# An eleven-place weight ring with places taken from x's low part, and the last head's K and V multiplied as a pair

**Profiler page.** How to read it: one execution, slowest core, us unless ns; L and a number is a source line. 1 busy time by engine, 2 the same in 40 slices (tenths; PEclk the granted TensorE clock), 3 DMA queues, 4 the chain that set the end, 5 groups by cost and what they waited for, 6 DMA issues and landing times.

```text
span 906.5 us, 10189 instructions; the slowest of 8 cores (899.3 to 906.5 us)
## 1 busy us (share of the span) xinstructions
PE 842.3 (93%) x3878; PEld 566.0 (62%) x3878; DVE 700.7 (77%) x760; ACT 580.9 (64%) x634; POOL 123.5 (14%) x117
## 2 busy tenths in 40 slices
PE   2988999999999999999989999999999999999988
PEld 1887447677878777776655666555555555555554
DVE  5897897687544455449778999888798987988988
ACT  6464785785443233438687788777677787777775
POOL 4654872201111111100000000000000000000000
PEclk9999999999999999999989999999999999999999
DMA  8883998122233234519999999999999999999994
GB/s 254 286 289 128 313 318 208 64 94 64 106 110 100 71 108 138 213 52 314 333 341 337 328 342 336 339 328 341 332 341 335 338 338 343 332 338 334 339 336 169
DMA packets 34796, 229.56 MB, mean 253 GB/s; under 512 B 4836, under 2 KB 5372, under 8 KB 8052
## 3 DMA queue, kind: packets, MB, share of 16 engines
q1 hardware_dynamic: 32364, 223.97, 73.8%
q0 software_dynamic: 2384, 4.94, 2.4%
HBM read 227.37 MB, written 3.00 MB: 254 GB/s over the span
## 4 chain that ended last, share of the span: by engine, by line
PE 40%; DMA 27%; DVE 18%; ACT 10%; issue 6%; SPq 0%; ACTq 0%; DVEq 0%
DMA w_raw<-in_w_down 17%; DVE w_low L1236 9%; PE part L789 8%; PE part L790 8%; PE part L795 7%; DMA w_raw<-in_w_up 7%; ACT w_high L934 6%; DVE conv L1516 2%; PE mean L841 2%; PE part L841 2%; PE mean L845 1%; PE part L845 1%; PE score_pair L891 1%; PE score_pair L895 1%; PE score_pair L890 1%
## 5 line engine op out<-in xcount | busy, mean ns | idle before, releaser
L1236 DVE TENSOR_TENSOR w_low<-w_raw,w_high 128x2048 fp32r<-128x2048 f32 x204 | 472.0, 2324 | 82.0 <-ACT w_high L934 80.3
L934 ACT CAST w_high<-w_raw 128x2048 fp32r<-128x2048 f32 x204 | 387.0, 1906 | 129.1 <-DMA w_raw<-in_w_up 53.4
L789 PE MATMUL part<-x_h,w_high 128*128 128x512 f32 x320 | 133.7, 418 | 0.4 <-ACT w_high L934 0.4
L790 PE MATMUL part<-x_l,w_high 128*128 128x512 f32 x320 | 125.6, 392 | 0.0
L795 PE MATMUL part<-x_h,w_low 128*128 128x512 f32 x320 | 80.2, 397 | 0.0
L890 PE MATMUL turned_bank<-w_high,x_h 128*72 128x512 f32 x192 | 76.6, 399 | 0.1
L891 PE MATMUL turned_bank<-w_high,x_l 128*72 128x512 f32 x192 | 76.3, 397 | 0.0
L890 PE MATMUL score_pair<-w_high,x_h 128*72 128x512 f32 x192 | 75.9, 396 | 0.0
L891 PE MATMUL score_pair<-w_high,x_l 128*72 128x512 f32 x192 | 75.6, 394 | 0.0
L789 PEld LDWEIGHTS part<-x_h,w_high 128*128 128x128 f32 x320 | 60.6, 189 | 17.2 <-issue 4.3
L790 PEld LDWEIGHTS part<-x_l,w_high 128*128 128x128 f32 x320 | 60.6, 189 | 16.0 <-issue 4.1
(11 more groups left out here) (244 smaller groups left out, 1261.0 us busy)
## 6 DMA issues: line engine op xcount, KB each, us to landing
w_raw<-in_w_up SPq DMA_DIRECT2D x96, 1024.0 KB, 22.0
w_raw<-in_w_down SPq DMA_DIRECT2D x48, 1024.0 KB, 21.7
w_raw<-in_w_in SPq DMA_DIRECT2D x20, 1024.0 KB, 4.9
w_raw<-in_w_wide SPq DMA_DIRECT2D x16, 1024.0 KB, 7.5
w_raw<-in_w_out SPq DMA_DIRECT2D x16, 1024.0 KB, 14.8
w_raw<-in_w_mem SPq DMA_DIRECT2D x8, 1024.0 KB, 10.7
x<-in_xT SPq DMA_DIRECT2D x4, 1024.0 KB, 16.5
mem<-in_memT SPq DMA_DIRECT2D x4, 512.0 KB, 11.0
```

The lines of the kernel that those rows point to most:

```text
L789: mm(out, w_h[:, w], high[:, k, :], start=k == 0, stop=False)
L790: mm(out, w_h[:, w], low[:, k, :], start=False, stop=False)
L934: nc.scalar.copy(high_of(c)[:], raw_of(c)[:]).then_inc(tile_high, 1)
L1236: vec.tensor_tensor(low_of(c)[:], raw_of(c)[:], high_of(c)[:].bitcast(F32), ALU.subtract).then_inc(tile_low, 1)
```

**Timings so far.**

- time of the kernel, median of 3 runs: 901.67 us (899.57 to 902.15)
- the profiled execution: 908.3 us
- its span on the slowest core (8 cores: 899.3 to 906.5): 906.5 us
- TensorE products, busy share: 93%
- VectorE, ScalarE, GpSimd, busy share: 77%, 64%, 14%
- bytes by DMA, mean rate over the span: 229.56 MB, 253 GB/s
- time of the load queue's packets, share of 16 DMA engines' span: 73.8%
- chain that ended last, by engine: TensorE 40%, DMA 27%, VectorE 18%, ScalarE 10%

**Task.**

```python
z = rmsnorm(x, g_attn) @ w_in                    # q_a | k_a | v_a | q_m | x_b | g_b
o_a = attn_a(norm(q_a), norm(k_a), v_a)          # 8 heads x 128, band of 9 chunks, bias by distance
o_m = softmax_attend(norm(q_m), mem_k, mem_v)    # 4 heads x 128, 256 memory tokens
o_b = rg_lru(causal_dwconv(x_b)) * gelu(g_b)     # width 512
x = x + concat(o_a, o_m, o_b) @ w_out            # 2048 x 2048
up = causal_dwconv(rmsnorm(x, g_ffn) @ w_up)     # 2048 x 12288
val, gate = split(up)
x = x + (gelu(gate) * val) @ w_down              # 6144 x 2048
```

**Patch.** Two units and the places change; no product, copy or split is added or dropped.

- There are eleven places from tile 44 on. Place 9 is room of its own (`open_room`), place 10 lies over the row buffers of the q, the memory mask and the recurrence's input, which are done with early (`IN_ROWS`). Places 6 and 7 now lie over the first two quarters of x's low part; x_raw, par_f, up_rows and gate_act lie over the other two. Tiles 44 to 54 go to places 4, 5, 8, 9, 10, 0, 1, 6, 7, 2, 3.
- k_a and v_a of head 7 are one unit, `last_units`: first both tiles' products with w_high, then both tiles' products with w_low. x's low part is used by the former alone. At each quarter of V's high products TensorE counts up `x_low_used`; places 6 and 7 wait for its first two counts, x_raw and par_f for the fourth, and so do the w_high copies of tiles 44 and 45.
- The evacuations of both units follow the split of tile 44. K's norm of head 7 moves into the output product: mean ahead of tile 45 (in score_pair, where it had a bank of the mean), root after the copy of tile 46, reciprocal after the split of tile 47. Job 11 moves with it: scores from ahead of tile 44 to ahead of 48, probabilities from 49 to 52, values from 52 to 55.
- The squares of the sum go to up_rows in place of z_rows_sq.

```diff
-RAW_F, HIGH_F = 9, 4
-RAW_TURN = [RAW_X, RAW_X + 1, RAW_X + 4] + list(range(RAW_X)) + [RAW_X + 2, RAW_X + 3]
+RAW_F, HIGH_F = 11, 4
+IN_MEM, IN_X_LOW, IN_GATES, IN_OPEN, IN_ROWS = (4, 5), (6, 7), 8, 9, 10
+RAW_TURN = list(IN_MEM) + [IN_GATES, IN_OPEN, IN_ROWS, 0, 1] + list(IN_X_LOW) + [2, 3]
+QUARTER = KT // 4
...
                 def load(c):
-                    if c in FROM_MEMORY:
...
+                    place = RAW[c]
+                    if c == FIRST_IN.get(place):
+                        if place in IN_MEM:
+                            sp.wait_ge(turn_ready, TURN["values", HM - 1] + 1)
+                            sp.wait_ge(mem_stored, 2 * 16)
+                        elif place in IN_X_LOW:
+                            sp.wait_ge(x_low_used, IN_X_LOW.index(place) + 1)
+                        elif place == IN_GATES:
+                            sp.wait_ge(mean_ready, MEAN[RT - 1, 1] + 1)
+                        elif place == IN_ROWS:
+                            sp.wait_ge(logits_ready, HM)
+                            sp.wait_ge(conv_ready, RT)
+                            sp.wait_ge(turn_ready, TURN["rows", U["q_a", 1]] + 1)
+                        elif place < RAW_X:
+                            sp.wait_ge(tile_used, RAW_BEFORE[c] + 1)
...
-                    if c == TILES_X + RAW_X + 1:
-                        sp.wait_ge(tile_used, TILES_X)
+                    if c == FIRST_IN[IN_X_LOW[1]]:
+                        sp.wait_ge(x_low_used, 4)
                         sp.dma_start(x_raw[:], x_own).then_inc(own_in, 16)
...
                 def norm_mean(u):
                     pe.wait_ge(z_squared, N_OF[u] + 1)
-                    begin_mean(u)
+                    if u == LAST_K:
+                        pe.wait_ge(logits_ready, JOBS - 1)
+                    else:
+                        begin_mean(u)
...
+                def last_units():
+                    for u in (LAST_K, LAST_K + 1):
+                        c, out = FIRST_TILE[u], part_banks[u % 2][:]
+                        pe.wait_ge(tile_high, c + 1)
+                        begin_part(u)
+                        for k in range(KT):
+                            if u == LAST_K and k % 4 == 0:
+                                beside(u, k // 4)
+                            if u == LAST_K and k == 8:
+                                turn_unit(u - 1)
+                            if u == LAST_K + 1 and k % 8 == 0:
+                                beside(LAST_K, 4 + k // 8)
+                            w = slice(k * P, (k + 1) * P)
+                            mm(out, w_high[HIGH[c]][:, w], x_h[:, k, :], start=k == 0, stop=False)
+                            ins = mm(out, w_high[HIGH[c]][:, w], x_l[:, k, :], start=False, stop=False)
+                            if u == LAST_K + 1 and k % QUARTER == QUARTER - 1:
+                                ins.then_inc(x_low_used, 1)
+                    for u in (LAST_K, LAST_K + 1):
+                        c, out = FIRST_TILE[u], part_banks[u % 2][:]
+                        pe.wait_ge(tile_low, c + 1)
+                        for k in range(KT):
+                            ins = mm(out, w_low[RAW[c]][:, k * P:(k + 1) * P], x_h[:, k, :], start=False, stop=k == KT - 1)
+                        ins.then_inc(tile_used, 1)
...
                 for n, k in enumerate(OUT_ORDER):
-                    beside(U_OUT, {5: 4, 8: 5}.get(n))
+                    beside(U_OUT, {4: 0, 8: 4, 11: 5}.get(n))
                     if n == 1:
+                        norm_mean(LAST_K)
                         turn_unit(U_OUT - 1)
...
-                    if HIGH_BEFORE[c] is not None:
+                    if c in (TILES_X, TILES_X + 1):
+                        act.wait_ge(x_low_used, 4)
+                    elif HIGH_BEFORE[c] is not None:
...
-                for n in range(1, AHEAD):
+                for n in range(AHEAD):
                     split(TILES_X + n)
+                norm_square(LAST_K)
                 for n in range(KT):
                     split(TILES_X + n + AHEAD)
-                    if n == 1:
+                    if n == 0:
+                        norm_root(LAST_K)
+                    elif n == 3:
                         exps(JOB_AT[U_OUT])
...
-                evacuate(U_OUT - 1)
-                for n in range(1, AHEAD):
-                    split(TILES_X + n)
+                split(TILES_X)
+                evacuate(LAST_K)
+                evacuate(LAST_K + 1)
+                split(TILES_X + 1)
                 for n in range(KT):
                     split(TILES_X + n + AHEAD)
-                    if n == 0:
-                        logits(JOB_AT[U_OUT])
-                    elif n == 1:
+                    if n == 1:
+                        norm_unit(LAST_K)
                         turned(U_OUT - 1)
                     elif n == 3:
+                        logits(JOB_AT[U_OUT])
+                    elif n == 5:
                         probs(JOB_AT[U_OUT])
...
```

More of the change, by code:

```diff
@@ L108 @@
 MEAN = {what: n for n, what in enumerate(MEANS)}
+LAST_K = U["k_a", HA - 1]
+assert MEANS[-1] == LAST_K and LAST_K == U_OUT - 2
 TURNS = ([("rows", u) for u, (kind, _, _) in enumerate(UNITS) if kind in BY_ROW]
@@ L163 @@
 RAW_BEFORE = [before(RAW, c) for c in range(N_TILES)]
-FROM_MEMORY = range(TILES_X, TILES_X + 2)
-FROM_GATES = TILES_X + 2
+FIRST_IN = {place: TILES_X + n for n, place in enumerate(RAW_TURN)}
 HIGH_BEFORE = [before(HIGH, c) for c in range(N_TILES)]
@@ L221, in encoder @@
         z_work = sb("z_work", [P, SLOTS])
+        rows_at = here()
         z_rows = sb("z_rows", [ROWS, WIDE])
         z_rows_sq = sb("z_rows_sq", [ROWS, WIDE])
+        masked_m = sb("masked_m", [ROWS, KEYS_M])
+        xb = sb("xb", [P, XB])
+        assert here() - rows_at >= 4 * TILE
+        open_at = here()
+        sb("open_room", [P, TILE])
         rows_inv = sb("rows_inv", [ROWS, TILES_4])
@@ L273, in encoder @@
         mem_h = place.take("mem_h", [P, KT, N_MEM], F32R)
-        place = Place(x_high_at, 8 * KT * SLOTS)
+        x_low_places = [x_low_at + 4 * n * TILE for n in range(2)]
+        place = Place(x_low_at + 2 * 4 * TILE, 2 * 4 * TILE)
+        x_raw = place.take("x_raw", [ROWS, D])
+        par_f = place.take("par_f", [P, N_PAR_F])
+        up_rows = place.take("up_rows", [ROWS, 2, WIDE])
+        gate_act = place.take("gate_act", [P, TILES_4, OUT])
+        place = Place(x_high_at, 4 * KT * SLOTS)
         spare = []
-        for n in range(RAW_F - RAW_X - 3 + HIGH_F - HIGH_X):
+        for n in range(HIGH_F - HIGH_X):
             place.take(f"spare{n}", [P, TILE])
             spare.append(place.last)
-        raw_places = [raw_at + 4 * n * TILE for n in range(RAW_X)] + [mem_k_at, mem_v_at] + spare[:2] + [gates_at]
-        high_places = [high_at + 4 * n * TILE for n in range(HIGH_X)] + spare[2:]
+        x1 = place.take("x1", [ROWS, D])
+        conv = place.take("conv", [P, 2, TILES_4, OUT])
+        ff_h, ff_l = ([place.take(f"{name}{n}", [P, TILES_4, ROWS], F32R) for n in range(2)] for name in ("ff_h", "ff_l"))
+        raw_places = [raw_at + 4 * n * TILE for n in range(RAW_X)] + [mem_k_at, mem_v_at] + x_low_places + [
+            gates_at, open_at, rows_at]
+        high_places = [high_at + 4 * n * TILE for n in range(HIGH_X)] + spare
         w_raw = [over(f"w_raw{n}", [P, TILE], a) for n, a in enumerate(raw_places)]
@@ L285, in encoder @@
         w_high = [over(f"w_high{n}", [P, TILE], a, F32R) for n, a in enumerate(high_places)]
-        x_raw = place.take("x_raw", [ROWS, D])
-        x1 = place.take("x1", [ROWS, D])
-        par_f = place.take("par_f", [P, N_PAR_F])
-        up_rows = place.take("up_rows", [ROWS, 2, WIDE])
-        conv = place.take("conv", [P, 2, TILES_4, OUT])
-        gate_act = place.take("gate_act", [P, TILES_4, OUT])
-        ff_h, ff_l = ([place.take(f"{name}{n}", [P, TILES_4, ROWS], F32R) for n in range(2)] for name in ("ff_h", "ff_l"))
         place = Place(rec_at, 4 * 6 * SLOTS)
@@ L318, in encoder @@
         tile_used = sem("tile_used")
+        x_low_used = sem("x_low_used")
         params_in = sem("params_in")
@@ L428, in mean_bank @@
         def mean_bank(what):
+            if what == LAST_K:
+                return score_pair
             return mean_banks[MEAN[what] % 2]
@@ L836, in gather @@
                             if c == TILES_X and rows is high and n == 0:
[L837 removed]
+                                pe.wait_ge(mean_read, len(MEANS) - 1)
                                 pe.wait_ge(part_read, PART[U_OUT - 2, "part"] + 1)
@@ L848, in _ @@
                 pe.wait_ge(consts, 1)
-                for u in range(U_OUT):
+                for u in range(LAST_K):
                     (rows_unit if UNITS[u][0] in BY_ROW else columns_unit)(u)
-                beside(U_OUT, 0)
+                last_units()
                 for n, k in enumerate(OUT_ORDER):
-                    beside(U_OUT, {5: 4, 8: 5}.get(n))
```

(4 more changed lines are left out.)

15 lines of the change are left out of this document (4 added, 11 removed).

**Forecast.** Bytes were taken to bound the tail from about 600 us, products the part up to the output product's end. Load 71 landing 14.2 us earlier, less 0 to 1 for the queue, gave 14: 901.67 to 888, range 882 to 896.

**After the run.** Run time went down by 1.1%.

The changed kernel takes 891.33 us (median of four, 890.84 to 892.03) against 901.32 (899.57 to 902.15): a ratio of 0.9892 with a 95% interval of 0.9875 to 0.9909. That is 10 us less; forecast were 14, to 888. Two repetitions, beside fresh runs of the kernel before, gave 0.9892 (0.9872 to 0.9912) and 0.9881 (0.9868 to 0.9894).

The account below looks back on a forecast made before the run.

Parts of the forecast that it names:

- Bytes bind the tail: Tail from about 600 us: loads at 3.11 us each set the pace, against 2.91 a tile for the engines.
- Rivals 3 and 5: Tail: engines bind it, no gain, 901, chance 0.04; or ScalarE's waits vanish, 880 or less, chance 0.02.
- The pair: K's and V's products of head 7: end at 404.8 to 405 against 405.83, all 11 places filled or filling.
- The output product: Stage after the pair: TensorE waits 2.5 us for ScalarE's copy; stage ends 2.2 later, x's turn starts 0.6 sooner.
- The median takes the same 14.: Whole kernel: the median of the runs, 901.67, gains the same 14 us as the profiled execution, to 888.
- Load 71 needs place and queue: issued at 463.4, landed 4.9 later.: End of the output product and turn: load 71 lands at 468.3 against 482.5, 14.2 us earlier.
- If the queue does not run dry ... 0 to 1 us goes there.: Tail's start, loads 72 and 73: two places free in 5.9 us where two loads take 6.2; holds narrowly.
- Rival 1: Output product: the last head's chain slips between the tiles without a wait; gain 18, 884; chance 0.12.
- Rival 2: Pair: V's marks fire only near 405, low places fill with the rest; gain 7, 895; chance 0.12.
- Rival 4: Output product: ScalarE's exponentials hold up the copies behind; 17 us more of waiting, slower, 905; chance 0.04.
- Rival 5: Tail: ScalarE's waits vanish, 2.91 a tile to the end; gain 20 or more, 880 or less; chance 0.02.
- The clock: Output product: a lower clock after the new 2.5 us wait was not priced; other end 2.7 us.

Follow-up runs that it names:

- e8: As e6, with a thirteenth place over K, V and the bias of the last head but one; 882.03 us, 0.9783 of the kernel before.
- e1: Changed kernel with the first loads into x's low part (places 6 and 7, x_raw) waiting for both units' end; 0.9970 of the kernel before.
- e2: Changed kernel with nine places, without open room and row buffers; pair, marks and moved norm stay; 0.9961 of the kernel before.
- e3: Kernel before with the two more places alone, units and output product in their old order; 0.9936 of the kernel before.
- e10: Changed kernel again, no edit, profiled beside the kernel before on one chip; median 892.06 us.
- e4: Changed kernel with the last head's exponentials one tile later on ScalarE, behind the copy of tile 50; 888.3 us, 0.9853 of the kernel before.
- e6: As e4, with a twelfth place over the attention mask and three small tensors; 886.06 us, 0.9833 of the kernel before.
- e9: Kernel before once more, no edit, profiled beside the changed kernel on one chip; median 902.20 us, profiled execution 902.06.
- e0: Kernel before, no edit, for a second profile; 1.0009 of its other runs on that chip, profiled execution 904.21 us.

**Why the prediction came out as it did.**

**Bytes bind the tail: shown.** Rivals 3 and 5 fall by the table's last column. Had the engines bound the tail, an earlier load 71 would have lengthened it; had places quickened it, e8 would have shortened it. It is 420 to 424 us throughout. A us of load 71 is nearly a us of time: against the profile of before on the same chip load 71 moves by 5.2, 5.4 and 7.3 in e1 to e3 and by 11.4, 14.7, 17.0 and 20.6 in e10, e4, e6 and e8, and the times fall by 2.7, 3.5 and 5.8, and by 10.1, 13.3, 15.5 and 19.6. Each time 1.0 to 2.5 us are missing, about the same for a small gain and a large one; where they go stays open.

ScalarE's waits for loads don't vanish either, they come later. In the changed kernel (who waited for whom, us in total, times, longest) none stand between 468 and 600; from 600 to 700 and from 700 to 800 there are, against the earlier trace rows:

```profile
ACT w_high L989 <- DMA w_raw<-in_w_up: 4.3, 4, 1.8
ACT w_high L989 <- DMA w_raw<-in_w_down: 1.8, 1, 1.8
```

```profile
ACT w_high L989 <- DMA w_raw<-in_w_up: 16.5, 17, 1.5
ACT w_high L989 <- DMA w_raw<-in_w_down: 7.7, 8, 1.7
```

and in e8, from 700 to 860:

```profile
ACT w_high L1007 <- DMA w_raw<-in_w_up: 17.1, 19, 1.9
ACT w_high L1007 <- DMA w_raw<-in_w_down: 12.5, 13, 1.5
```

A larger stock lasts longer; when it is used up, each tile waits for its bytes as before. Forecast was a start of these waits from about 700 on; the first stands between 660 and 680. The rule of the Trainium skill that a gap that repeats on the engine that should be full can mean too few buffers (Perfetto Trace Analysis, "Optimization Strategy", the section behind the one that the prediction names) doesn't fit these gaps: with four more places than before, in e8, the gaps from 700 on are still there, beside a DMA share of 1.00.

**The pair: came out.** The profiles differ by 354.4 - 352.7 = 1.7 us in the end of tile 39, so the forecast times stand 1.7 high. Loads 51, 52, x_raw, 53 and 54 were forecast for 391, 393, 397.5, 401 and 405, less 1.7: 389.3, 391.3, 395.8, 399.3, 403.3. They went at 389.6, 391.4, 396.2, 399.9 and 403.5.

**The output product: the mechanism came out, a little short.** The scores of head 7 stand behind tile 47 with 0.26 of idle (forecast 0.4), TensorE waits 1.92 for ScalarE's copy (forecast 2.5), 0.2 for its split (forecast 0.5), and goes on at 425.10 (forecast 425.0 after the shift). Scores and the handover to the sum into x, TensorE and VectorE in order of time:

```profile
416.39 1.27 PE L733 MATMUL score_pair<-k_a,q 128*72 128x512 f32 x4 [0.26 <-issue]
...
454.96 0.69 PE L926 MATMUL score_pair<-par,x 72*128 72x72 f32 x8
...
457.47 0.61 PE L926 MATMUL score_pair<-par,x 72*128 72x72 f32 x4 [1.53 <-DVE x_l L1546]
```

```profile
451.32 2.29 DVE L1294 TENSOR_TENSOR w_low<-w_raw,w_high 128x2048 fp32r<-128x2048 f32 x1 [0.47 <-ACT w_high L989]
453.55 0.67 DVE L1542 TENSOR_TENSOR x<-mean,x_raw 72x512 f32<-72x512 f32 x1
```

Of the wait of 1.15 ahead of the last split 0.47 is left, where none was forecast, and the turning begins without the 2.98 of the earlier trace rows, with 1.53 inside it. The stage took 51.4 where 50.8 was worked out, and 52.6 on two of the eight cores. Tile 60 was forecast 0.6 earlier than before; it came 0.1 earlier on the core read (109.5 for 109.6) and 0.6 later on the median (109.5 for 108.9): what the turn gives back is no more than what the stage takes.

**What the 14 missed.** The stream did not stay ahead up to load 70, as the prediction had it: the shares of 0.95 and 0.79 above say that the queue waited for places. As load 71 had to wait for tile 60 anyway, that alone did not set its time. Three terms of the sum were mis-sized, in the medians over cores of the table.

1. "The median takes the same 14." It doesn't: the sum was made on one core of one execution, 908.3. Load 71 lands 128.1 after tile 39 on the core read, 127.4 on its median core, and 126.6 on that of e9. So 0.7 of the 14.2 is the choice of the core, and 0.8 is the difference of two executions; e0, with 127.8, says that this one is no more than the spread of the kernel before. The tail of the 908.3 execution is longer as well, 424.3 for 420.2. The two profiled spans differ by 17.4 (906.5 to 889.1), of which about 1.7 lie ahead of the end of tile 39, 12.7 up to load 71 and 3.1 behind it; the medians differ by 10.
2. "Load 71 needs place and queue: issued at 463.4, landed 4.9 later." That it waits for tile 60 is right (462.29, with the empty queue ahead of it). Forecast was 468.3 - 354.4 = 113.9 after tile 39, measured on the core read 468.1 - 352.7 = 115.4, by 0.6 for tile 60 and 5.8 from issue to landing instead of 4.9, and 115.2 on the median. 1.3 us.
3. "If the queue does not run dry ... 0 to 1 us goes there." From 464 to 500 its share was 0.98, and 0.95 in e10; a share under 1.00 there was a sign of being wrong by the prediction's own words. From 500 to 600 it was 1.00. Taken was 0, measured 1.1 more than in e9 (421.3 for 420.2), which, as said, may be spread and not the queue.

14.2 - 1.5 - 1.3 - 1.1 = 10.3, and 10.2 is what e9 and e10 differ by at the end. The terms are differences of one table, so they have to add up; the sum says where the 4 us are, not that each term has its cause. That bytes bind the tail, that load 71 waits for tile 60, and that its gain reaches the end, but for 1 to 2.5 us, came out.

**Rival 1** (a stage without a wait, 884) is what e4 comes to in mechanism: a shorter stage ahead of tile 60 is earned at the end, 888.3 there. **Rival 2** (marks late, 895) is e1, with 2.7 of gain where 7 stood: load 71 lands 5.2 earlier than in e0, and not all of that reaches the end. **Rival 4** needed 17 us more of waiting; the longest wait of TensorE in the stage is 1.92. **Rival 5** has a slip in its sum: 463.4 + 143 x 2.91 + 8 is 887.5, a gain of 19 and not of 20 or more; and in the bounds 455.7 - 452.0 is 3.7, not 3.8. Neither changes the forecast.

**The clock.** No price was put on the 1.92 us wait, and none was due: the granted clock is 1.00 from 416 to 454. It falls at the turn into the feed-forward part, where small products and a wait of 1.53 stand together: 0.83 from 454 to 464 (0.66 before, with 2.98), between the levels 1.2 and 2.4 GHz.

**What to carry to other kernels.**

Find the moment from which a queue never stops, and how many bytes follow; if the end minus that moment is the same in two runs, only what moves the moment counts, be it places, marks fired in the middle of a product, or one instruction in another engine's order. Room for one more load ahead of such a stream is worth one load's time, here 2.3 to 3.6 us, and early marks and places add up; multiplying two tiles as a pair holds their places longer, and without the marks e1 kept 2.7 of the 5.8 that the places alone gave. Make the sum on the median core of an execution near the median, and compare from an event ahead of the change: one core of one execution here held 1.5 us of the expected gain.

**What the hardware showed.**

- A load issued into an empty queue landed 5.8 us later at the turn on core 0 of the changed kernel, and 4.7 to 6.0 on the five cores with the longer way to tile 60, where the row had 4.9 and the steady pace is 3.11. A queue fed by single places, one after another, ran at 315 to 326 GB/s for 36 us (464 to 500, changed kernel and e10), for 339.
- In the changed kernel and the runs made from it tile 60 follows tile 59 by 5.8 us or by 7.2 to 7.4, core by core and run by run. On a core with the longer one the products behind the turn take 0.63 to 0.68 us (changed kernel, core 0, from 457.83 on, granted clock 0.83 over the stretch, between the levels 1.2 and 2.4 GHz), on one with the shorter 0.39 to 0.43 (e4, core 0, from 450.21 on, clock 1.00 from 450 to 460), after the same wait of 1.5. What decides between the two after like waits stays open.
